# Staging and scoring the second attention's first two heads inside its values' projection

## What was changed

SyncE loads the first two gate rows ahead of the last chunks of the values' projection. GpSimd stages the first four heads' queries and keys, one tile between every two cuts, and the first pair's values between two later cuts. TensorE scores the first head after the second chunk, and the second head after the third chunk, of the values' second half; the idle matmuls around these scorings are left out in this attention. The second half of the values is copied out of PSUM by ScalarE, behind the first two heads' exponentials, and no longer by VectorE; TensorE waits for it just ahead of the first transposes.

```diff
@@ SyncE
-            over_chunks(sp, RAW, FIRST["out1"] + RAW, load)
...
-            for h in range(FOX0, FOX0 + FOX_H):
+            over_chunks(sp, RAW, FIRST["fox"] + 19, load)
+            load_row(FOX0)
+            load_row(FOX0 + 1)
+            over_chunks(sp, FIRST["fox"] + 19, FIRST["out1"] + RAW, load)
+            for h in range(FOX0 + 2, FOX0 + FOX_H):
                 load_row(h)
@@ GpSimd
-            over_chunks(pool, FIRST["out0"] + WS - 1, FIRST["out1"] + WS - 1, cut)
-
-            pool.wait_ge(evac, E_FOX - 2)
-            stage_pair(0, QF[:, 0, :], KF[:, 0, :])
-            stage_pair(1, QF[:, 1, :], KF[:, 1, :])
-            pool.wait_ge(evac, E_FOX)
+            c = FIRST["fox"] + 16
+            over_chunks(pool, FIRST["out0"] + WS - 1, c + 3, cut)
+            pool.wait_ge(evac, E_FOX - 3)
+            stage(AQH[:, 0, :], AQL[:, 0, :], QF[:, 0, :], staged)
+            cut(0, c + 3)
+            stage(AKH[:, 0, :], AKL[:, 0, :], KF[:, 0, :], staged)
+            cut(0, c + 4)
+            stage(AQH[:, 1, :], AQL[:, 1, :], QF[:, 1, :], staged)
+            cut(0, c + 5)
+            stage(AKH[:, 1, :], AKL[:, 1, :], KF[:, 1, :], staged)
+            cut(0, c + 6)
+            pool.wait_ge(evac, E_FOX - 1)
             stage_values(0, VF[:, :, 0:P])
+            cut(0, c + 7)
+            cut(0, c + 8)
             normalise(FOX0)
@@ TensorE, attend
-                occupy(3, 8)
-                qk(first)
-                occupy(3, 6)
-                qk(first + 1)
-                occupy(3, 5)
+                if first == 0:
+                    occupy(3, 8)
+                    qk(first)
+                    occupy(3, 6)
+                    qk(first + 1)
+                    occupy(3, 5)
                 for h in range(first, last + 1):
                     if h + 2 <= last:
                         qk(h + 2)
+                    if h == FOX0:
+                        pe.wait_ge(evac, E_FOX)
@@ TensorE, the projection
-            tokens(chunk0 + 20, 4)
-            pe.wait_ge(evac, E_FOX - 1)
+            def first_scores(h):
+                pe.wait_ge(evac, E_FOX - 1)
+                qk(h)
+            tokens(chunk0 + 20, 4, steps=[[], [(first_scores, FOX0)], [(qk, FOX0 + 1)], []])
             attend(FOX0)
@@ VectorE
-            for n in range(2):
-                ve.wait_ge(chunk_used, c + 20 + 4 * n)
-                ve.tensor_copy(VF[:, :, UNIT * n:UNIT * (n + 1)], PS[:, 4 * n:4 * n + 4, :]).then_inc(evac, 1)
+            ve.wait_ge(chunk_used, c + 20)
+            ve.tensor_copy(VF[:, :, 0:UNIT], PS[:, 0:4, :]).then_inc(evac, 1)
@@ ScalarE, attend
                 exps(first)
                 exps(first + 1)
+                if first == FOX0:
+                    act.wait_ge(chunk_used, FIRST["fox"] + 24)
+                    act.copy(VF[:, :, UNIT:], PS[:, 4:8, :]).then_inc(evac, 1)
```

## The program it belongs to

```python
def _fox_attend(q, k, v, log_f):
    ...
    c = jnp.cumsum(log_f, axis=1)
    ...
        s = jnp.einsum('bqhd,bkhd->bhqk', q_b, k, preferred_element_type=jnp.float32) * (d ** -0.5)
        s = s + cq_b[..., :, None] - ck[:, :, None, :]
        qpos = i * BLOCK_Q + jnp.arange(BLOCK_Q)
        s = jnp.where(kpos[None, :] <= qpos[:, None], s, NEG_INF)
        w = jax.nn.softmax(s, axis=-1).astype(v.dtype)
        return jnp.einsum('bhqk,bkhd->bqhd', w, v)
    ...

def _odd_mixer(x, w_in, b_f, w_out):
    q, k, v, f = _split(x @ w_in, ODD_SPLIT)
    log_f = jax.nn.log_sigmoid((f + b_f).astype(jnp.float32))
    o = _fox_attend(...)
    return o @ w_out
```

## The kernel as it stood

| what | value |
|---|---|
| time, median of 3 runs (lowest to highest) | 2059.25 us (2057.09 to 2059.43) |
| the profiled execution: its time, its span | 2058.62 us, 2056.8 us |
| mean granted TensorE clock, share of full speed | 0.989 |
| TensorE busy (matmuls) | 1984.4 us, 96% |
| GpSimd busy | 1281.9 us, 62% |
| VectorE busy | 884.6 us, 43% |
| ScalarE busy | 307.3 us, 15% |
| TensorE's share of the chain that ended last | 81% |

### Profiler output for the unedited kernel

One profiled execution on the slowest core, in us unless ns is written; L12 is line 12 of the kernel. 1 busy time (PEld: TensorE's weight loads), 2 busy tenths in 40 slices (PEclk: granted clock), 3 DMA queues, 4 the chain that ended last, 5 costly groups with the idle time before them and its releaser, 6 DMA issues.

```text
span 2056.8 us, 24737 instructions
## 1 busy us (share of the span) xinstructions
PE 1984.4 (96%) x9280; PEld 1643.0 (80%) x9280; DVE 884.6 (43%) x1218; ACT 307.3 (15%) x596; POOL 1281.9 (62%) x831
## 2 busy tenths in 40 slices
PE   9889999999997999999999999998999899999998
PEld 8778778888886878888788888876787778888886
DVE  3468182243338510373642343375458950000234
ACT  1048120000003100263300000031221120000001
POOL 5488566667764555785576667755453456666675
PEclk9999999999999999999999999999999999999999
DMA  6310333232332222212233223232221123323332
GB/s 209 123 42 1 92 93 102 92 101 93 99 116 62 83 92 83 72 43 71 82 113 100 94 94 101 92 103 72 75 80 54 55 89 95 100 92 101 92 100 74
DMA packets 53410, 181.31 MB, mean 88 GB/s; under 512 B 6553, under 2 KB 9291, under 8 KB 53211
## 3 DMA queue, kind: packets, MB, share of 16 engines
q1 hardware_dynamic: 46512, 165.17, 25.6%
q10 hardware_dynamic: 6826, 15.11, 2.2%
HBM read 176.56 MB, written 3.70 MB: 88 GB/s over the span
## 4 chain that ended last, share of the span: by engine, by line
PE 81%; DVE 11%; POOL 5%; ACT 1%; issue 1%; DMA 0%; POOLq 0%; DVEq 0%
PE PS L571 79%; PE PS L728 1%; POOL WL L483 1%; DVE X L1373 1%; DVE X L1374 1%; POOL WH L480 1%; DVE X L1335 1%; DVE STL L1590 1%; PE PS L793 1%; POOL AQL L489 1%; POOL AKL L489 1%; DVE XTL L1364 1%; POOL PB L512 1%; DVE OT L1619 1%; DVE X L1435 0%
## 5 line engine op out<-in xcount | busy, mean ns | idle before, releaser
L480 POOL TENSOR_SCALAR WH<-RW 128x1024 fp32r<-128x1024 f32 x303 | 359.3, 1186 | 697.0 <-PE PS L571 654.9
L483 POOL TENSOR_TENSOR WL<-RW,WH 128x1024 fp32r<-128x1024 f32 x303 | 770.6, 2543 | 25.3
L571 PE MATMUL PS<-XTH,WH 128*128 128x512 f32 x1168 | 458.4, 392 | 5.5 <-POOL WL L483 2.6
L571 PE MATMUL PS<-XTL,WH 128*128 128x512 f32 x1168 | 456.0, 390 | 0.0
L571 PE MATMUL PS<-XTH,WL 128*128 128x512 f32 x1168 | 455.7, 390 | 0.0
L571 PE MATMUL PS<-WL,HSH 128*128 128x512 f32 x688 | 267.5, 390 | 2.1 <-POOL WL L483 2.1
L571 PE MATMUL PS<-WH,HSH 128*128 128x512 f32 x688 | 267.7, 389 | 0.0
L571 PE MATMUL PS<-WH,HSL 128*128 128x512 f32 x688 | 267.7, 389 | 0.0
L571 PEld LDWEIGHTS PS<-XTH,WH 128*128 128x128 f32 x1168 | 219.9, 188 | 54.3 <-DVE XTL L1364 3.9
L571 PEld LDWEIGHTS PS<-XTH,WL 128*128 128x128 f32 x1168 | 220.0, 188 | 46.4
L571 PEld LDWEIGHTS PS<-XTL,WH 128*128 128x128 f32 x1168 | 220.2, 188 | 44.5
(11 more groups left out here) (311 smaller groups left out, 2364.0 us busy)
## 6 DMA issues: line engine op xcount, KB each, us to landing
RW<-stream SPq DMA_DIRECT2D x303, 512.0 KB, 3.6
BC<-gate_rows SPq DMA_DIRECT2D x16, 256.0 KB, 3.2
G<-gain_rows ACTq DMA_DIRECT2D x5, 512.0 KB, 4.2
XS<-xt ACTq DMA_DIRECT2D x4, 512.0 KB, 7.9
X<-x ACTq DMA_DIRECT2D x1, 2048.0 KB, 12.0
G<-bias_vecs ACTq DMA_DIRECT2D x4, 512.0 KB, 5.6
out<-X SPq DMA_DIRECT2D x4, 512.0 KB, 2.6
bias_rows<-QM ACTq DMA_DIRECT2D x1, 1536.0 KB, 6.9
```

Of the source, the lines that this page charges most:

```text
L480: pool.tensor_scalar(WH[:, j % WS, :], RW[:, j % RAW, :], 1.0, 1.0, ALU.mult, ALU.mult).then_inc(hi_split, 1)
L483: pool.tensor_tensor(WL[:, j % WS, :], RW[:, j % RAW, :], WH[:, j % WS, :].bitcast(F32), ALU.subtract).then_inc(lo_split, 1)
L571: return pe.matmul(o, a, b, start=start, stop=stop)
```

## A guess before measuring

TensorE bounds the values' projection, a chain of short dependent steps the attention's start; two inner scorings add 5.7 us to the projection, the third ends at 856.6, transposes come 6.9 us earlier, little comes back: 2052.4 us, range 2050.2 to 2054.8.

## On the chip

The kernel needs nearly the same time, 0.3% less.

The changed kernel takes 2051.02 us (median of 9 runs, 2049.24 to 2053.88); beside it the kernel before takes 2057.09 us (9 runs, 2056.0 to 2059.43). The ratio is 0.997, 95% interval 0.9962 to 0.9979: 6.1 us less, by the interval 4.3 to 7.8 us. The profiled execution took 2051.84 us, its span is 2050.0 us, and its mean granted clock 0.989 as before.

A forecast was written before the change was run, and what follows sets the result against it.

The forecast's parts named there:

- TensorE bounds the projection, a chain of short steps the start of the attention, and what is won before the first transposes stays won: Values' projection and second attention's start: a chunk takes TensorE about 5.44 us; after the first transposes, TensorE work follows one another.
- the 15.5 us between the projection's end and the first transposes: Second attention's start, 848.01 to 863.50: TensorE's useful work there is only three heads' scores.
- Each inner scoring costs 2.86 us, so the transposes come 6.9 us earlier: Two scorings inside the projection: it ends 5.7 us later, at 853.7; third head until 856.6, transposes 6.9 us earlier.
- GpSimd's staging, its normalising and ScalarE's copy of the values' second half are done in time: Before the first transposes: cut plus staged tile 5.49 us against 5.44, normalising ends near 852, copy about 855.8.
- The 19 idle matmuls that go lay in waiting time, so nothing is lost with them: Second attention's start: the 19 idle matmuls left out lay in waiting time.
- The strongest way to a slower kernel is that GpSimd's staging delays the chunks: In the projection: five staged tiles delaying their chunks in full, 9.8 us against 6.9, gives 2062 us; slower, chance 0.03.
- 2052.4 us, 6.85 below the median of then: Whole kernel: predicted time 2052.4 us, range 2050.2 to 2054.8; chance of faster by over 0.2% 0.86.

## Afterwards

### Why the time fell, and where the prediction held

The main cause: before, GpSimd staged the first heads and TensorE scored them one after the other behind the values' projection, and the first transposes started 37.05 us behind a common mark in that projection (VectorE's copy of the values' first half). With the change they start 30.67 us behind it, and from there the attention runs at TensorE's own pace. The measured time fell by 6.1 us, 4.3 to 7.8 by the interval.

In the traces the 6.38 us split into three parts. The kernel before lost about 1.5 us to its own clock: TensorE waited 0.44 us for the staging ahead of the first scoring, and behind that the granted clock was 0.50 (1.2 of 2.4 GHz) from about 853 to 856 us. With two more idle matmuls in that wait and nothing else changed, the clock stayed at 1.00 there and the transposes came 35.52 us behind the mark, 1.53 earlier. With the staging moved into the projection, both scorings left behind it, and idle matmuls in the two waits for the masks, they came at 33.39: another 2.13 us, for the staging. The last 2.72 us come from scoring two heads inside the projection, where the masks are made while TensorE multiplies the next chunk, so that TensorE has neither waits nor idle matmuls left ahead of the first transposes. The medians don't resolve these parts: with the clock part alone the time was that of the kernel before (2056.91 us against 2056.74), with staging and idle matmuls it was 2052.28 against 2057.98, 5.7 us less.

All parts hang on TensorE's clock. With the staging moved, both scorings left behind the projection and nothing in the mask waits (1.19 and 1.09 us), the granted clock was 0.50 for about 24 us, and the kernel took 2060.82 us against 2056.74 before. With all of the change but the early gate rows, TensorE waited 1.83 us for a mask, the clock fell, and at 2057.29 us the gain was gone. The changed kernel shows a clock of 1.00 through this stretch.

The prediction, step by step:

- *TensorE bounds the projection, a chain of short steps the start of the attention, and what is won before the first transposes stays won.* Right in the main. The first transposes were 6.38 us earlier, the third 6.71, and VectorE's first pass over the next up-projection 7.19 (1162.88 less 826.45 before, 1156.01 less 826.77 after). A little more was won behind the first transposes, where the prediction saw TensorE alone: before, TensorE waited 0.51 us for GpSimd ahead of the second transposes. And of the 15.5 us between the projection's end and the first transposes, which it put down to short dependent steps, about 1.5 were the lower clock.
- *Each inner scoring costs 2.86 us, so the transposes come 6.9 us earlier.* The mechanism was right and the term too small. A scoring put between two chunks set the next chunk back by 2.98 us (from one chunk's last matmul to the next chunk's first, 837.22 to 840.43, less the 0.23 that this step takes without a scoring), and the chunks behind the two took 0.17 us more together; the projection ended 6.1 us later instead of 5.7. That, 0.08 us ahead of the third scoring and 0.04 in it are the missing half microsecond.
- *GpSimd's staging, its normalising and ScalarE's copy of the values' second half are done in time.* Right. A staged tile and a cut took 5.44 us, a chunk's time; normalising ended at 852.84 (forecast near 852); ScalarE's copy took 1.88 us and ended at 856.53, 0.9 us ahead of the transposes.
- *The 19 idle matmuls that go lay in waiting time, so nothing is lost with them.* True of where the first eight stood, wrong as a whole account: with the 19 alone left out of the kernel before, the granted clock was 0.50 for some 17 us instead of 3 and the time was 2064.52 us against 2056.74. They could be left out because the change leaves TensorE no wait in their place.
- *The strongest way to a slower kernel is that GpSimd's staging delays the chunks.* It didn't delay them. The way that did cost time, in the kernels with a part of the change undone, was one that the prediction never named: a short wait of TensorE, by a late row or a mask, with the lower clock beside it. The fall from about 853 to 856 us in the trace of the kernel before pointed to it.
- *2052.4 us, 6.85 below the median of then.* Measured 2051.02, 6.07 below the median of nine runs of before. Two misses partly cancel in the total, and that is luck: the kernel before came out 2.2 us lower in nine runs than in the three known then, and the gain was forecast 0.8 us too large.

What stays open: in the kernel before with two more idle matmuls in its wait of 0.44 us, the clock fell from about 865 to 868 us while TensorE was busy throughout, and in the changed kernel without the early gate rows a second time, from about 872 to 875.5. The changed kernel, and the one with early staging and idle matmuls in the waits for the masks, show no fall in the same work. What sets this off was not tried. Shown is that with these waits filled or gone the clock stayed up where it had fallen; that a wait is what it takes is not. One trace stands for each kernel, and runs of the same kernel spread: 26 of the kernel before go from 2054.29 us, at a mean granted clock of 0.992, to 2060.43, at 0.988. A microsecond or two in one trace need therefore not stand in the median. No other part of the change was undone by itself, such as moving the copy back to VectorE, and the early gate rows were not tried alone.

### What to carry to other kernels

Work that stands between two stages of a busy engine can go inside the first one, where the helpers have idle time in each step: here 1.91 us of GpSimd per chunk held a staged tile of 1.96. Move a chain of short steps so far that TensorE meets no wait at all, operands from DMA among them, or fill the waits that remain; here early staging alone, with the waits for masks left unfilled, took 2060.82 us against 2056.74 without any of the change, and with them filled 2052.28 against 2057.98. When a change takes out idle matmuls, read the granted clock of that stretch before and after, not only the busy times.

### What was not expected of the hardware

Waits of about a microsecond came with half the clock for much longer. With staging moved into the projection and scoring left behind it, the granted clock fell during a wait of TensorE of 1.19 us and was 0.50 for about 24 us of scorings and transposes, with one more wait of 1.09 us among them. With the gate rows loaded late, it fell some 2 us behind a wait of 1.83 us and was 0.50 for about 6.8 us, most of them matmuls of a chunk without a wait. At the lower clock a matmul of 512 columns in the projection followed the last one after 0.43 us instead of 0.23. Twelve idle matmuls, 2.7 us of TensorE's time, put into the two waits of 1.19 and 1.09 us brought the first transposes 4.0 us forward.
